# The last four pre-norms of a two-block transformer: token scale in the turn, feature scale and shift per partition, and another order of feed-forward weight splits

## The chip, the cores and the metric

The kernel runs on one core of a Trainium2 chip. The metric is device time in microseconds (us) of one execution. TensorE (PE) multiplies, VectorE (DVE) and ScalarE (ACT) work on its sums and on the activations, GpSimd (POOL) does a few scalar operations and issues small transfers, and SyncE (SP) issues the weight transfers.

## The reference

A batch of one with 256 tokens of 1024 features goes through a first block (a hybrid of convolution and matrix memory, then a mixture of 32 experts) and a second block of two layers. All is f32. The change concerns the second block, and the final norm of the first, which feeds it:

```python
def rmsnorm_2(x, g):
    xf = x.astype(jnp.float32)
    y = xf * lax.rsqrt(jnp.mean(xf * xf, axis=-1, keepdims=True) + EPS)
    return (y * g.astype(jnp.float32)).astype(x.dtype)

    for i in range(DEPTH_2):
        ...
        h = rmsnorm_2(x, norm1_g[i]) * (1.0 + scale1) + shift1
        ...                             # y: differential attention (layer 0) or grouped attention (layer 1)
        x = x + gate1 * y
        h = rmsnorm_2(x, norm2_g[i]) * (1.0 + scale2) + shift2
        x = x + gate2 * swiglu(h, f_w_in[i], f_w_out[i])

    return rmsnorm_2(x, final_g)
```

`swiglu` is silu(h W_gate) * (h W_up), then W_out, with 2816 hidden features. `scale`, `shift` and `gate` are rows of 1024 that depend on the condition, not on the token.

## The kernel before

Each engine has a queue of its own that it works through in the order of the code; semaphores join them. Activations exist in two layouts: `x` and `h` hold tokens on the partitions (two token tiles of 128, 1024 features along a row), `hT` holds features on the partitions (8 chunks of 128 features by 256 tokens). A norm is computed in the first layout and a projection needs the second.

A norm goes so: ScalarE squares a token tile and sums it (`squares`, L1361), GpSimd multiplies, adds and takes the power -0.5 (`root`, L659 and L662), VectorE multiplies by the token scale and by a row (1 + scale) * gain and then adds the shift row (`norm`, L1668 and L1671), TensorE turns 128x128 pieces against the identity (`norm_turn`, through `fill`, L790), and ScalarE copies them out of the banks into `hT` (L1355). The rows come by broadcast transfers of GpSimd (`load_mod`, `load_gain`), and `gain` (L1659) multiplies them together. Norm 2 is the final norm of the first block (L2033) and directly behind it norm 3 opens the first attention; norms 4, 5 and 6 precede feed-forward 0, attention B and feed-forward 1; norm 7 ends the program (L2217).

`by_tokens` (L878) is a projection: 8 f32 products per output of 128x512. `residual` (L1843, L1847) and `add_sums` (L1858, L1861) multiply sums by the gate row and add them to `x`, half a row at a time.

A feed-forward works on products of split numbers: every weight w is taken as a rounded high part (ScalarE's cast, L1547) plus the rest (VectorE's subtraction, L2136, which writes over the weight), and likewise the activations (`h_high`, L1534, and `h_low`, L2123); of the four products three are made. There are 11 steps of 256 hidden features. A step has a gate and an up sum (`gate_up`, L1255, 48 products each), Silu on ScalarE (L1538), its product with the up sum on VectorE (L2128 to L2131), and the product with W_out (`down_`, L1271, 24 products). The splits of the next step are made meanwhile; there are three buffers for high parts (gate, up, down). The loop covers steps 2 to 10; the last `down_` stands behind it, and its split (L1569) uses the buffer of the `down_` before it.

Weights stream through a ring of six slots in a fixed order, and a slot is loaded again when TensorE reports it used.

## Time and profile before

| | us |
|---|---|
| median of 3 runs (lowest, highest) | 1664.68 (1663.19, 1667.05) |
| the profiled execution, its own time | 1664.87 |
| its span, first to last instruction | 1662.9 |
| TensorE busy in the span | 1434.6 (86%) |
| VectorE busy | 587.1 (35%) |
| ScalarE busy | 317.8 (19%) |
| GpSimd busy | 178.8 (11%) |

A busy TensorE may be a slow one: its clock is granted at 2.4 GHz or at 1.2 GHz, and the profile gives the granted share of full speed for each stretch. The chain of waits follows the program back from its last instruction to whatever released each step; what stands in it sets the end, and everything else lay beside it. An f32 product appears as two instructions.

### The profile page before, as it was taken

To read this page: it belongs to the slowest core of one execution; us is meant where nothing else is said; L and a number is where in the kernel's file an instruction comes from. 1 tells how busy PE (TensorE), PEld (TensorE's weight loads), DVE (VectorE), ACT (ScalarE), POOL (GpSimd) and SP (SyncE) were. 2 spreads that over 40 slices of the span, in tenths; PEclk is the share of its full clock that TensorE was granted. 3 is DMA by queue.
4 is the path that set the end of the run, shared out by engine and by line. 5 is a ranking of instruction groups with operands and counts; after the bars stand their busy time and mean duration, and the time that the engine had idled before them with its cause. 6 is when DMAs were issued, how large, how long until landed. Compare 5 with 4: busy or idle time off the path is not lost.

```text
span 1662.9 us, 19013 instructions
## 1 busy us (share of the span) xinstructions
PE 1434.6 (86%) x7803; PEld 896.1 (54%) x7803; DVE 587.1 (35%) x987; ACT 317.8 (19%) x475; POOL 178.8 (11%) x242
## 2 busy tenths in 40 slices
PE   4899999687799988989888698669999796799996
PEld 1554333344655444444443244439999545389995
DVE  1335644522412111111111301645555425255554
ACT  1101000211110000000000102423333114143331
POOL 1000000002033131312211200010000100000000
PEclk7999999888799999999999799889999897989998
DMA  9889999523579999999999743024645531044620
GB/s 333 305 312 388 387 387 391 221 90 125 214 310 425 427 426 428 424 426 427 427 426 410 261 152 121 6 76 153 210 169 202 184 125 51 26 152 162 217 101 25
DMA packets 140538, 420.02 MB, mean 253 GB/s; under 512 B 5875, under 2 KB 51012, under 8 KB 123971
## 3 DMA queue, kind: packets, MB, share of 16 engines
q1 hardware_dynamic: 135906, 405.50, 63.4%
q0 software_dynamic: 4288, 12.70, 2.4%
q10 hardware_dynamic: 288, 1.05, 0.2%
q8 instruction: 39, 0.64, 0.2%
q14 instruction: 17, 0.13, 0.0%
HBM read 418.12 MB, written 1.11 MB: 252 GB/s over the span
## 4 chain that ended last, share of the span: by engine, by line
PE 59%; DMA 25%; DVE 7%; SPq 3%; ACT 3%; issue 2%; POOL 1%; DVEq 0%; POOLq 0%; ACTq 0%
DMA ring<-in_w_e_up 19%; PE bank L878 16%; PE bank L1255 15%; PE bank L1271 7%; PE bank L1054 5%; DMA ring<-in_w_in 5%; PE bank L869 3%; PE bank L825 2%; PE bank L790 2%; PE bank L1066 1%; SPq L435 1%; PE bank L1088 1%; PE bank L1040 1%; PE bank L848 1%; DMA hT<-in_qk_conv_b 1%
## 5 line engine op out<-in xcount | busy, mean ns | idle before, releaser
L878 PE MATMUL bank<-ring,hT 128*128 128x512 f32 x672 | 298.0, 605 | 7.6 <-DMA ring<-in_w_in 4.0
L1054 PE MATMUL bank<-ring,hT 128*64 128x256 f32 x2048 | 231.6, 382 | 25.3 <-DMA ring<-in_w_e_up 14.7
L878 PEld LDWEIGHTS bank<-ring,hT 128*128 128x128 f32 x672 | 129.3, 194 | 174.3 <-issue 161.3
L1255 PE MATMUL bank<-h_high,w_high_part 128*128 128x256 f32 x704 | 200.0, 284 | 13.9 <-DVE ring_low L2136 13.9
L1255 PE MATMUL bank<-h_low,w_high_part 128*128 128x256 f32 x704 | 200.2, 284 | 0.0
L1054 PEld LDWEIGHTS bank<-ring,hT 128*64 128x64 f32 x2048 | 145.1, 137 | 102.0 <-DMA ring<-in_w_e_up 24.1
L1255 PE MATMUL bank<-h_high,ring_low 128*128 128x256 f32 x704 | 199.9, 284 | 0.0
L2136 DVE TENSOR_TENSOR ring_low<-ring,w_high_part 128x2048 fp32r<-128x2048 f32 x66 | 151.0, 2292 | 88.6 <-ACT w_high_part L1547 76.7
L1255 PEld LDWEIGHTS bank<-h_high,w_high_part 128*128 128x128 f32 x704 | 135.6, 193 | 15.5 <-issue 14.7
L1088 PE MATMUL bank<-ring,phase 128*64 128x512 f32 x512 | 119.6, 609 | 19.8 <-DMA ring<-in_w_e_down 16.6
L1255 PEld LDWEIGHTS bank<-h_low,w_high_part 128*128 128x128 f32 x704 | 134.8, 191 | 0.7
L1255 PEld LDWEIGHTS bank<-h_high,ring_low 128*128 128x128 f32 x704 | 134.9, 192 | 0.0
L1547 ACT CAST w_high_part<-ring 128x2048 fp32r<-128x2048 f32 x64 | 121.1, 1899 | 60.8 <-PE bank L1271 60.8
L1999 DVE COPY hT<-bank 64x512 f32<-64x512 f32 x64 | 44.1, 689 | 165.2 <-PE bank L1088 164.8
L790 PE MATMUL bank<-ident,h 128*128 128x128 f32 x176 | 37.2, 384 | 67.1 <-DVE h L1671 37.9
L1990 DVE TENSOR_TENSOR phase<-phase,bank 128x256 f32<-128x256 f32 x32 | 13.5, 421 | 216.2 <-ACT phase L1462 216.2
L1462 ACT ACTIVATE phase<-bank 128x256 f32<-128x256 f32 x32 | 12.3, 383 | 402.8 <-PE bank L1054 402.8
L1088 PEld LDWEIGHTS bank<-ring,phase 128*64 128x64 f32 x512 | 37.6, 139 | 91.6 <-issue 91.0
L825 PE MATMUL bank<-ring,csb 128*32 128x512 f32 x576 | 69.8, 626 | 11.1 <-DMA ring<-in_w_ada 11.1
L1271 PE MATMUL bank<-w_high_part,f_high 128*128 128x512 f32 x176 | 70.4, 400 | 8.7 <-DVE ring_low L2136 8.7
L659 POOL TENSOR_SCALAR stat<-stat 128x1 f32<-128x1 f32 x16 | 8.7, 545 | 600.9 <-ACT h L1361 600.9
L790 PEld LDWEIGHTS bank<-ident,h 128*128 128x128 f32 x176 | 29.6, 199 | 78.1 <-DVE h L1671 43.7
(332 smaller groups left out, 1529.2 us busy)
## 6 DMA issues: line engine op xcount, KB each, us to landing
ring<-in_w_e_gate SPq DMA_DIRECT2D x32, 2048.0 KB, 24.2
ring<-in_w_e_up SPq DMA_DIRECT2D x32, 2048.0 KB, 23.3
ring<-in_w_e_down SPq DMA_DIRECT2D x32, 2048.0 KB, 23.2
ring<-in_ada_w SPq DMA_DIRECT2D x24, 2048.0 KB, 19.1
ring<-in_f_w_in SPq DMA_DIRECT2D x44, 1024.0 KB, 6.4
ring<-in_w_ada SPq DMA_DIRECT2D x12, 2048.0 KB, 14.9
ring<-in_f_w_out SPq DMA_DIRECT2D x22, 1024.0 KB, 5.4
ring<-in_w_in SPq DMA_DIRECT2D x10, 2048.0 KB, 19.8
```

Source lines behind the costliest of these rows:

```text
L435: sp.dma_start(dst, src).then_inc(sems[g % NS], 16)
L790: last = pe.transpose(tpb[k % 2][0:cols_, c0:c0 + rows_], src, ident[0:rows_, 0:rows_])
L825: last = pe.matmul(sc[w][32 * q:32 * q + 32, :], csb[:, v + k, :], s[:, k, :], start=(k % 2 == 0), stop=(k % 2 == 1))
L869: last = pe.matmul(o[:, b * S:(b + 1) * S], s[:, k, c0:c0 + P], hT[:, k, :], start=(k == 0), stop=(k == KC - 1))
L878: last = pe.matmul(o[:, :], lhs[:, k, t * P:(t + 1) * P], rhs[:, k, :], start=(k == 0), stop=(k == kc - 1))
L1054: last = pe.matmul(sc[0][64 * n:64 * n + 64, m * 256:(m + 1) * 256], xw[:, b % 2, k, :], s[:, k, n * 256:(n + 1) * 256], start=(k == 0), s ...
L1088: last = pe.matmul(sc[1][h0:h0 + 64, :], trs[:, j * P + 64 * n_:j * P + 64 * n_ + 64], s[:, kk, n * 512:(n + 1) * 512], start=(kk == 0), s ...
L1255: last = pe.matmul(sc[m][:, u * S:(u + 1) * S], w[z][:, k, u, :], (hhi, hlo)[y][:, k, :], start=(k == 0 and z == y), stop=(k == KC - 1 and ...
L1271: last = pe.matmul(acc[2 * t + n][:, :], (fhi, flo)[y][:, b, m, t * P:(t + 1) * P], w[z][:, m, n * 512:(n + 1) * 512], start=start and m = ...
L1547: act.copy(high(kind), unit(kind, g)).then_inc(w_high, 1)
L1999: ins = dve.tensor_copy(ysb[64 * u:64 * u + 64, u ^ (b % 2), :], sc[1][64 * u:64 * u + 64, :])
L2136: dve.tensor_tensor(unit(kind, g, ring_low), unit(kind, g), high(kind).bitcast(F32), ALU.subtract).then_inc(w_low, 1)
```

## The change

Five things are changed.

1. The scale and shift rows of the four norms 3 to 6 are loaded as rows of 128 (`vrows`, 96 of them), turned once, ahead of the output projection of the first block, and stand then as columns per feature (`vcols`); `gs` is (1 + scale) * gain for the four norms. Their broadcast rows and the rows of gain are no longer loaded.
2. `norm_feature` replaces the turning of a normed `h`: the piece of `x` itself is multiplied by a diagonal matrix `dg` that holds the token scale, as a plain f32 product, 8 for a token tile, into four banks. Then 128x256 chunks are read out of the banks with the feature scale and shift as per-partition operands: in norms 3 and 5 by ScalarE and VectorE in turn, in norms 4 and 6 by ScalarE, while VectorE rounds each chunk into `h_high`.
3. The power on GpSimd becomes a square root on ScalarE and a reciprocal on VectorE. In norms 4 to 7 the squares are summed by half rows. Norms 2 and 3 are joined: VectorE multiplies x by the final gain, and the second root is taken from that product's squares with a scale from the first.
4. The first gate/up step of a feed-forward (`first_gate_up`) makes the products without `h_low` first, and its weight splits stand ahead of the residual.
5. The split of the last `down_` goes to the gate buffer and stands between the two Silus of the last step; `add_sums` waits for each half row by itself.

The diff, cut to this:

```diff
+            pool.wait_ge(h_done, 2)
+            step(pool.memset(eps6, RMS_EPS))
+            settle()
+            pool.dma_start(vrows[0:16, :], a["norm1_g_2"].rearrange("l (c p) -> (l c) p", p=P)).then_inc(vrows_in, 16)
+            pool.dma_start(vrows[16:32, :], a["norm2_g_2"].rearrange("l (c p) -> (l c) p", p=P)).then_inc(vrows_in, 16)
+            for m in range(14, 18):
+                wait_stored(pool, m)
+            for l in range(1, 3):
+                for z in range(2):
+                    r0 = 32 * l + 16 * z
+                    pool.dma_start(vrows[r0:r0 + 16, :], mod_dram[l, 3 * z:3 * z + 2, :].rearrange("v (c p) -> (v c) p", p=P))\
+                        .then_inc(vrows_in, 16)
...
+            def norm_feature(q, src):
+
+                for t in range(TT):
+                    pe.wait_ge(dg_ready, 2 * q + t + 1)
+                    for c in range(KC):
+                        last = pe.matmul(turn_bank(q, c)[:, t * P:(t + 1) * P], src[:, t, c * P:(c + 1) * P], dg[:, t, :],
+                                         start=True, stop=True)
+                        if t == 1 and c % 2 == 1:
+                            last.then_inc(nt_full, 1)
...
+            pe.wait_ge(vrows_in, 16 * 6)
+            fill([(vrows, 0)])
...
-            norm_turn(2)
+            norm_feature(0, h)
...
+                def first_gate_up(g):
+
+                    def products(m, u, pairs, start, stop):
+                        w = (high(m), unit(m, g, ring_low))
+                        for z, y in pairs:
+                            for k in range(KC):
+                                if m == u == z == y == 0:
+                                    wait_chunk(pe, 2 * l + 1, k, "dve")
+                                last = pe.matmul(sc[m][:, u * S:(u + 1) * S], w[z][:, k, u, :], (hhi, hlo)[y][:, k, :],
+                                                 start=(start and k == 0 and z == y), stop=(stop and k == KC - 1 and y == 1))
+                                if m == u == z == y == k == 0:
+                                    pay(last)
+                        return last
+
+                    for m in range(2):
+                        ready(0, m, None)
+                        if f0:
+                            pe.wait_ge(f_done, f0 - 1 + m)
+                        products(m, 0, ((0, 0), (1, 0)), True, False)
+                    pe.wait_ge(x_low, 2 * (l + 1))
+                    for m in range(2):
+                        products(m, 0, ((0, 1),), False, True)
+                        products(m, 1, ((0, 0), (1, 0), (0, 1)), True, True).then_inc(f_full, 1)
+                    owed[0] += 1
...
-                    w = (high(2), unit(2, g, ring_low))
+                    w = (high(0 if stop else 2, True), unit(2, g, ring_low))
...
-                gate_up(0, base, 0)
+                first_gate_up(base)
...
-            squares(2)
-            squares(3)
-            to_feature_major(hT)
+            act.activation(warm, eps6, ACT.Sqrt)
+            for t in range(TT):
+                wait_x(act, 2, t)
+                act.activation(junk, x[:, t, :], ACT.Square, accum_out=stat[:, 2, t:t + 1]).then_inc(sq_done, 1)
+                act.wait_ge(sq_done, 4 + 2 * t + 1)
+                act.activation(st1[:, 0, t:t + 1], stat[:, 2, t:t + 1], ACT.Sqrt, bias=eps6, scale=1.0 / D).then_inc(root_done, 1)
+                act.wait_ge(y_ready, t + 1)
+                act.activation(mod[:, 0, :], h[:, t, :], ACT.Square, accum_out=stat[:, 3, t:t + 1]).then_inc(sq_done, 1)
+                act.wait_ge(sq_done, 4 + 2 * t + 2)
+                act.wait_ge(scale_ready, t + 1)
+                act.activation(st1[:, 1, t:t + 1], stat[:, 3, t:t + 1], ACT.Sqrt, bias=eps6, scale=st1[:, 4, t:t + 1])\
+                   .then_inc(root_done, 1)
...
+            def half_squares(n, order):
+
+                act.activation(warm, eps6, ACT.Sqrt)
+                for k, (u, t) in enumerate(order):
+                    if u == 0:
+                        act.wait_ge(x_first, TT * (n - 4) + t + 1)
+                    else:
+                        wait_x(act, n, t)
+                    act.activation(h[:, t, u * 512:(u + 1) * 512], x[:, t, u * 512:(u + 1) * 512], ACT.Square,
+                                   accum_out=st4[:, n - 4, t, u:u + 1]).then_inc(sq_done, 1)
+                    act.wait_ge(sq_done, 8 + 4 * (n - 4) + k + 1)
+                    if u == 0:
+                        act.activation(st1[:, 0, t:t + 1], st4[:, n - 4, t, 0:1], ACT.Identity, bias=eps6, scale=1.0 / D)\
+                           .then_inc(mean_half, 1)
+                    else:
+                        act.wait_ge(mean_half, TT * (n - 4) + t + 1)
+                        act.activation(st1[:, 1, t:t + 1], st4[:, n - 4, t, 1:2], ACT.Sqrt, bias=st1[:, 0, t:t + 1], scale=1.0 / D)\
+                           .then_inc(root_done, 1)
+
+            def modulate(q):
+
+                act.wait_ge(gs_ready, 1)
+                for c in (range(KC) if NORMS[q][1] else (0, 1, 4, 5)):
+                    act.wait_ge(nt_full, 4 * q + c // 2 + 1)
+                    act.activation(hT[:, c, :], turn_bank(q, c), ACT.Identity, scale=gs[:, q, c:c + 1],
+                                   bias=vcols[:, SHIFT[q] + c:SHIFT[q] + c + 1]).then_inc(ht_act, 1)
+
+            modulate(0)
...
+                half_squares(4 + 2 * l, BY_HALF)
+                modulate(2 * l + 1)
...
-                for m in range(2):
-                    silu(m, f0 + 2 * (FJ - 1) + m + 1)
                 g = base + 2 * FJ - 1
                 wait_item(act, g)
-                act.wait_ge(used_late, g - LATE)
-                act.copy(high(2), unit(2, g)).then_inc(w_high, 1)
+                silu(0, f0 + 2 * (FJ - 1) + 1)
+                act.copy(high(0, True), unit(2, g)).then_inc(w_high, 1)
+                silu(1, f0 + 2 * (FJ - 1) + 2)
 
             swiglu(0)
-            squares(5)
-            to_feature_major(hT)
+            half_squares(5, BY_TOKEN)
+            modulate(2)
...
-                    if l:
-                        dve.wait_ge(facc_full, TT * (l - 1) + t + 1)
                     for n in range(2):
+                        if l:
+                            dve.wait_ge(facc_full, 2 * TT * (l - 1) + 2 * t + n + 1)
                         s = step(dve.tensor_tensor(tmp[:, n, :], acc[2 * t + n][:, :], mod[:, 5, n * 512:(n + 1) * 512], ALU.mult))
                         settle(s)
                         xs = x[:, t, n * 512:(n + 1) * 512]
                         ins = dve.tensor_tensor(xs, xs, tmp[:, n, :], ALU.add)
                         if n == 1:
                             ins.then_inc(x_done, 1)
+                        elif l:
+                            ins.then_inc(x_first, 1)
+                    if l == 0:
+                        wait_gain(dve, 2)
+                        dve.wait_ge(x_done, TT + t + 1)
+                        dve.tensor_tensor(h[:, t, :], x[:, t, :], gvec[:, :], ALU.mult).then_inc(y_ready, 1)
...
-            gain(3, 1, 1)
+            dve.wait_ge(tp_free, 14)
+            for q in range(4):
+                ins = dve.scalar_tensor_tensor(gs[:, q, :], vcols[:, SHIFT[q] + 8:SHIFT[q] + 16], 1.0,
+                                               vcols[:, GAIN[q]:GAIN[q] + 8], ALU.add, ALU.mult)
+            ins.then_inc(gs_ready, 1)
...
+            def modulate(q):
+
+                for c in (range(KC) if NORMS[q][1] else (2, 3, 6, 7)):
+                    if NORMS[q][1]:
+                        wait_chunk(dve, q, c, "act")
+                        dve.tensor_copy(hhi[:, c, :], hT[:, c, :]).then_inc(ht_dve, 1)
+                    else:
+                        dve.wait_ge(nt_full, 4 * q + c // 2 + 1)
+                        dve.tensor_scalar(hT[:, c, :], turn_bank(q, c), gs[:, q, c:c + 1],
+                                          vcols[:, SHIFT[q] + c:SHIFT[q] + c + 1], ALU.mult, ALU.add).then_inc(ht_dve, 1)
+
+            def inverse_root(dst, t, n):
+
+                dve.wait_ge(root_done, 4 + TT * (n - 4) + t + 1)
+                now(dve.reciprocal(dst, st1[:, 1, t:t + 1]))
+
+            def norm_diag(n):
+
+                for t in range(TT):
+                    r_ = st1[:, 2, t:t + 1]
+                    inverse_root(r_, t, n)
+                    dve.tensor_scalar(dg[:, t, :], ident[:, :], r_, None, ALU.mult).then_inc(dg_ready, 1)
+
             for t in range(TT):
-                dve.wait_ge(rstd_done, TT * 2 + t + 1)
-                dve.wait_ge(x_done, TT + t + 1)
-                dve.scalar_tensor_tensor(x[:, t, :], x[:, t, :], rstd[:, 2, t:t + 1], gvec[:, :], ALU.mult, ALU.mult)\
-                   .then_inc(x_done, 1)
-            norm(3, 1, 2, True)
+                first_, third = st1[:, 2, t:t + 1], st1[:, 3, t:t + 1]
+                dve.wait_ge(root_done, 2 * t + 1)
+                now(dve.reciprocal(first_, st1[:, 0, t:t + 1]))
+                now(dve.tensor_scalar(third, first_, 1.0 / D, None, ALU.mult))
+                dve.tensor_tensor(st1[:, 4, t:t + 1], third, first_, ALU.mult).then_inc(scale_ready, 1)
+                dve.wait_ge(root_done, 2 * t + 2)
+                now(dve.reciprocal(third, st1[:, 1, t:t + 1]))
+                dve.tensor_scalar(dg[:, t, :], ident[:, :], first_, third, ALU.mult, ALU.mult).then_inc(dg_ready, 1)
+            dve.wait_ge(gs_ready, 1)
+            modulate(0)
+            for t in range(TT):
+                dve.tensor_scalar(x[:, t, :], h[:, t, :], st1[:, 2, t:t + 1], None, ALU.mult).then_inc(x_done, 1)
...
+                residual(projected, l + 1)
+                norm_diag(4 + 2 * l)
+                modulate(2 * l + 1)
+                for u in range(2):
+                    wait_chunk(dve, 2 * l + 1, 4 * u + 3, "dve")
+                    c0 = slice(4 * u, 4 * u + 4)
+                    dve.tensor_tensor(hlo[:, c0, :], hT[:, c0, :], hhi[:, c0, :].bitcast(F32), ALU.subtract).then_inc(x_low, 1)
...
-                for m in range(2):
-                    times_up((FJ - 1) % 3, m, f0 + 2 * (FJ - 1) + m + 1)
-                split(2, FJ - 1, base + 2 * FJ - 1)
+                times_up((FJ - 1) % 3, 0, f0 + 2 * (FJ - 1) + 1)
+                split(2, FJ - 1, base + 2 * FJ - 1, last=True)
+                times_up((FJ - 1) % 3, 1, f0 + 2 * (FJ - 1) + 2)
                 add_sums(l + 1)
 
-            gain(5, 2, 1)
-            swiglu(0)
-            norm(5, 2, 4, True)
+            swiglu(0, "ao")
+            norm_diag(5)
+            modulate(2)
```

In the rows that follow, `h_high` and `h_low` are the split activations, `w_high_part` and `ring_low` the split weights, and `mod` is the buffer that holds `dg`, `gs`, the columns and the small sums of the norms. First VectorE, from the residual of attention A to the first step of feed-forward 0, before:

```order
L1843 TENSOR_TENSOR part<-bank,mod 128x512 [waits gemm_full]
L1847 TENSOR_TENSOR x<-x,part 128x512 [waits gemm_free_dve]
L1668 SCALAR_TENSOR_TENSOR h<-x,rstd,mod 128x1024 [waits rstd_done,mod_in3,g_used]
L1671 TENSOR_TENSOR h<-h,mod 128x1024 [waits dve_step]
L1668 SCALAR_TENSOR_TENSOR h<-x,rstd,mod 128x1024 [waits rstd_done]
L1671 TENSOR_TENSOR h<-h,mod 128x1024 [waits dve_step]
L1659 SCALAR_TENSOR_TENSOR mod<-mod,arow 128x1024 [waits mod_in1,g_in1]
L2123 TENSOR_TENSOR h_low<-hT,h_high 128x1024 [waits x_high] x2
L2136 TENSOR_TENSOR ring_low<-ring,w_high_part 128x16x128 [waits w_high] x2
```

and in the changed kernel:

```order
L2266 TENSOR_TENSOR ring_low<-ring,w_high_part 128x16x128 [waits w_high] x2
L1938 TENSOR_TENSOR part<-bank,mod 128x512 [waits gemm_full,mod_in2]
L1942 TENSOR_TENSOR x<-x,part 128x512 [waits gemm_free_dve]
...
L1942 TENSOR_TENSOR x<-x,part 128x512 [waits gemm_free_dve]
L2150 RECIPROCAL mod<-mod 128x1 [waits root_done]
L2157 TENSOR_SCALAR mod<-ident,mod 128x128 [waits dve_step]
L2150 RECIPROCAL mod<-mod 128x1 [waits root_done]
L2157 TENSOR_SCALAR mod<-ident,mod 128x128 [waits dve_step]
L2141 CAST h_high<-hT 128x256 [waits ht_act] x8
L2283 TENSOR_TENSOR h_low<-hT,h_high 128x1024 [waits ht_dve] x2
```

The two weight splits moved from the end of the stretch to its front; the two passes over 1024 features for each tile are gone, and two reciprocals, two diagonals and eight casts stand in their place. On TensorE, the first gate/up step of feed-forward 0 in the changed kernel:

```order
L891 MATMUL bank<-mod,x 128x128 [waits dg_ready]
L891 MATMUL bank<-mod,x 128x128 x7
L1307 MATMUL bank<-h_high,w_high_part 128x256 [waits ht_dve,w_low]
L1307 MATMUL bank<-h_high,w_high_part 128x256 [waits ht_dve] x7
L1307 MATMUL bank<-h_high,ring_low 128x256 x8
L1307 MATMUL bank<-h_high,w_high_part 128x256 [waits w_low]
L1307 MATMUL bank<-h_high,w_high_part 128x256 x7
L1307 MATMUL bank<-h_high,ring_low 128x256 x8
L1307 MATMUL bank<-h_low,w_high_part 128x256 [waits x_low]
L1307 MATMUL bank<-h_low,w_high_part 128x256 x7
L1307 MATMUL bank<-h_high,w_high_part 128x256 x8
L1307 MATMUL bank<-h_high,ring_low 128x256 x8
```

Before, 16 turnings stood there, and the 96 products of the step followed with a `h_high` and a `h_low` product in alternation behind one wait. Now eight products wait for one chunk each, and the low activations come last. On ScalarE, at the end of feed-forward 0, before:

```order
L1561 COMPARE_AND_BRANCH
L1538 ACTIVATE phase<-bank 128x256 [waits f_full] x2
L1569 CAST w_high_part<-ring 128x2048 [waits ring_used_late,ring_full_late1]
L1361 ACTIVATE h,stat<-x 128x1024 [waits x_done] x2
L1355 COPY hT<-bank 128x4x128 [waits tp_full] x4
```

and in the changed kernel:

```order
L1659 COMPARE_AND_BRANCH
L1634 ACTIVATE phase<-bank 128x256 [waits f_full,ring_full_late1]
L1665 CAST w_high_part<-ring 128x2048
L1634 ACTIVATE phase<-bank 128x256 [waits f_full]
L1569 ACT_TABLE_LOAD
L1569 ACTIVATE mod<-mod 128x1
L1575 ACTIVATE h,mod<-x 128x512 [waits x_first]
L1579 ACTIVATE mod<-mod 128x1 [waits sq_done]
L1575 ACTIVATE h,mod<-x 128x512 [waits x_done]
L1583 ACTIVATE mod<-mod 128x1 [waits mean_half,sq_done]
```

The cast no longer waits for a used slot (`ring_used_late`, reported by the `down_` before it) and stands between the Silus; the squares are halves with a small operation behind each.

## Rows read from the trace of the kernel before

**Rows 1.** The chain that ended last: share of the span by engine (page, part 4).

```profile
PE 59%; DMA 25%; DVE 7%; SPq 3%; ACT 3%; issue 2%; POOL 1%; DVEq 0%; POOLq 0%; ACTq 0%
```

**Rows 2.** The chain in order of time, from the experts on: start us, us, what.

```profile
939.01 84.43 PE bank L878 x192
...
1077.13 27.75 PE bank L878 x64
...
1120.98 25.51 PE bank L1255 x192
...
1152.04 11.31 PE bank L1255 x96
...
1326.59 30.26 PE bank L878 x64
...
1459.03 25.44 PE bank L1255 x192
```

**Rows 3.** Timeline behind the experts: start us, us, engine, what [idle before <-releaser].

```profile
921.15 0.69 DVE L1858 TENSOR_TENSOR part<-bank,mod 128x512 f32<-128x512 f32 x1 [3.79 <-PE bank L1066]
...
932.09 1.23 DVE L1671 TENSOR_TENSOR h<-h,mod 128x1024 f32<-128x1024 f32 x1
```

**Rows 4.** Groups of instructions by line and form: count | busy us, mean ns of one.

```profile
L1509 ACT ACTIVATE phase<-bank,phase 128x256 f32<-128x256 f32 x32 | 14.7, 476 | 3.6 <-DVE phase L2072 3.6
...
L2084 DVE RECIPROCAL phase<-phase 128x4 f32<-128x4 f32 x8 | 1.4, 170 | 0.8 <-ACT phase L1509 0.8
...
L1965 DVE TENSOR_SCALAR phase<-ident,phase 128x128 f32<-128x128 f32 x8 | 1.7, 282 | 0.0
...
L1538 ACT ACTIVATE phase<-bank 128x256 f32<-128x256 f32 x20 | 7.7, 383 | 70.2 <-PE bank L1255 70.2
...
L1547 ACT CAST w_high_part<-ring 128x2048 fp32r<-128x2048 f32 x29 | 55.0, 1899 | 30.4 <-PE bank L1271 30.4
...
L2136 DVE TENSOR_TENSOR ring_low<-ring,w_high_part 128x2048 fp32r<-128x2048 f32 x29 | 66.4, 2292 | 37.4 <-ACT w_high_part L1547 37.4
...
L1524 ACT ACTIVATE hT<-bank,subcol 128x512 f32<-128x512 f32 x3 | 2.1, 687 | 9.8 <-PE bank L790 9.8
```

**Rows 5.** Timeline in attention A, products of 128x128 in f32.

```profile
1044.86 1.06 PE L1199 MATMUL bank<-phase 128*128 128x128 f32 x8
```

**Rows 6.** Timeline from the end of attention A to feed-forward 0.

```profile
1104.90 0.69 DVE L1843 TENSOR_TENSOR part<-bank,mod 128x512 f32<-128x512 f32 x1 [5.45 <-PE bank L878]
...
1108.83 1.09 PE L790 MATMUL bank<-ident,h 128*128 128x128 f32 x8 [3.96 <-DVE h L1671]
...
1112.09 1.97 PE L790 MATMUL bank<-ident,h 128*128 128x128 f32 x8 [2.17 <-DVE h L1671]
...
1120.98 0.55 PE L1255 MATMUL bank<-h_high,w_high_part 128*128 128x256 f32 x1 [6.92 <-DVE ring_low L2136]
```

**Rows 7.** The chain at the end of feed-forward 0.

```profile
1298.29 5.57 PE bank L1271 x24
...
1303.93 1.91 ACT w_high_part L1569
...
1308.20 4.42 PE bank L1271 x12
...
1317.48 0.70 DVE x L1861
```

**Rows 8.** Timeline, the last multiplication of the program.

```profile
1658.25 1.28 DVE L2217 SCALAR_TENSOR_TENSOR h<-x,rstd,arow 128x1024 f32<-128x1024 f32 x1 [0.93 <-POOL rstd L662]
```

**Rows 9.** ScalarE ahead of the first block's output projection.

```profile
370.42 0.58 ACT L1355 COPY hT<-bank 128x512 f32<-128x512 f32 x1 [0.27 <-PE bank L790]
```

**Rows 10.** GpSimd between the stores of modulation rows and the experts.

```profile
333.57 0.20 POOL L659 TENSOR_SCALAR phase<-phase 128x8 f32<-128x8 f32 x1 [32.29 <-DVE phase L1814]
```

**Rows 11.** Stretches of attention A: busy us of each engine, PEclk is the granted clock.

```profile
1027.00:1030.00 3.00, 2.72 (x16) 2.15 (x15) 0.00 (x0) 2.04 (x4) 0.00 (x0) 0.65 0.00 0
...
1030.00:1033.00 3.00, 2.33 (x18) 1.79 (x17) 0.15 (x1) 1.17 (x2) 0.00 (x0) 0.78 0.00 0
```

135 lines of the change are left out of this document (65 added, 70 removed).

## The prediction

> **What bounds the kernel now.** I read the chain of waits first, then the timeline at the places where the chain leaves TensorE, and last the stretches with their granted clock. Over the whole span the chain lies on TensorE for 59% and on DMA for 25% [rows 1]; the DMA part ends with the experts. Behind them no transfer ends a wait: the chain is matmuls [rows 2], broken at five places by a norm, and the reader is to see there that TensorE stands still while VectorE, ScalarE and GpSimd hand one token tile to each other. I call them N1 (experts to attention A), N2 (attention A to feed-forward 0), N3 (feed-forward 0 to attention B), N4 (attention B to feed-forward 1) and N5 (the last norm). All the terms lie there. The trace ran in 1664.87 us, 0.19 above the median of the runs, so I take the sum from it without a correction; 1.97 of it lies outside the span.
>
> **N1.** The expert sums reach VectorE at 921.15 [rows 3] and the first projection starts at 939.01 [rows 2]. After the change VectorE does the four multiply-add pairs (eight operations of 0.69), with a product of x and the final gain behind each token tile (1.23 each, priced by the addition of the same size) [rows 3]: it is through at about 929.1. Then for tile 0 three scalar operations at 0.17 to 0.28, a square root on ScalarE, a reciprocal and the scaled identity (0.28) [rows 4]: about 1.4, so TensorE starts at 930.5. The trace shows no product with a diagonal. The nearest row is a plain f32 product of the same size: 8 instructions, 4 products, 1.06 us, 0.25 each [rows 5]. TensorE has then idled for 9 us and runs at 1.2 GHz; by the two turning rows (1.97 against 1.09 [rows 6]) that is 1.8 times as long, 0.45. ScalarE's second root of tile 0 waits for a scalar of VectorE, and the squares of tile 1 are queued behind it; they, two roots and VectorE's scalars have tile 1 scaled at 933.6, half a microsecond before TensorE is through with tile 0, so 16 products take 7.2 and the projection starts at 937.8. That is 1.2 earlier, and it no longer begins at 1.2 GHz: its 192 instructions took 84.43 where three times the 64 of another projection make 83.25 [rows 2]. N1 gives 2.4; with the clock not yet back, 1.2.
>
> **N2 and N4.** Now the last projection ends at 1104.9 and the first feed-forward product is at 1120.98, at 1.2 GHz: two gate/up pairs take 25.51 [rows 2, 6] where two at 11.31 would be 22.62. They end at 1146.5. In between stand the squares, GpSimd's power, two VectorE passes of 1024, turning, two casts of the activations, and the first weight splits. The splits go ahead of the residual: ScalarE casts 2 x 1.90 and VectorE subtracts 2 x 2.29 [rows 4] from 1077 on, beside the 27.75 us of the projection [rows 2], and VectorE is done at about 1083.7, before the first residual, a quarter of those 27.75 behind 1077.1, at 1084.1. That is how I cost the moved work at nothing; without this cover the second subtraction would delay the residual, of which only the last pair ends a wait.
> After the change: last residual 1106.3; reciprocal 0.17 and scaled identity 0.28 [rows 4], TensorE at 1106.8. Tile 1's root comes meanwhile (it has until 1108.8), so 16 products at 0.25 run through to 1110.7. ScalarE takes the eight chunks from 1109.3. A 128x256 activation with a scale and a shift per partition is not in the trace: below lies the Silu (0.38), above the 512-wide one with a scale (0.69), nearest is the Exp with a bias (0.48) [rows 4]; I take 0.48 every chunk, the last at 1113.2, its cast on VectorE at 1113.5. The first eight products therefore crawl from 1110.7 to 1113.6. At 11.31/96 = 0.118 each, 24 products without the low activations last to 1116.4; VectorE needs two subtractions for these, until 1116.0, so they are just hidden. 64 more end at 1124.0. Then the new wait: the next gate weights are split after the first gate sum is full, through Silu 0.38, cast 1.90, subtraction 2.29 [rows 4] and about 0.2 of handing over, 4.8 in all. Before, 48 products (5.65) lay behind that sum, now 32 (3.8), so TensorE waits 1.0. The second pair ends at 1136.4 instead of 1146.5: 10.0 for N2. N4 has the same rows (25.44 for its first two pairs [rows 2]): 10.0. With chunks at 0.38 and 0.69, the ends are 10.8 and 8.4.
> The Trainium skill, "ScalarE: Activation LUTs", What ACT_TABLE_LOAD costs, gives 186 ns plus 0.833 per element plus 93 for each per-partition operand, with 93 overlapped: an estimate of 0.49 a chunk; by it N2 would give 9.9. By the same rule the Exp with its one such operand lasts 0.49, and the trace has 0.48.
>
> **End of both feed-forwards, N3 and N5.** After the last product of the loop TensorE waits: cast 1.91, subtraction 2.29, resumption at 1308.20, 4.3 us; its first twelve products take 4.42, some at 1.2 GHz [rows 4, 7]. With the split in the other buffer and ahead of the second Silu, both engines have it done during the last gate/up and the loop's last 5.57. The 24 products then run from 1303.9 to 1309.5, and the first sum of each tile is released three products earlier. Following VectorE's 0.69 operations from there, x is complete at 1311.8 instead of 1318.2 [rows 7]: 6.4. From x to the projection it was 8.4 (1326.59), and the projection took 30.26 against 27.75 [rows 2]. Now: reciprocal and scaled identity, TensorE at 1312.3, 16 products to 1316.2, the chunks shared by ScalarE and VectorE keep ahead of the 0.87 us that each projection product takes. N3 gives 10.4 in start and 2.5 in clock: 13.0.
> N5: the sums are complete 6.4 earlier as in N3; the second tile's root no longer passes GpSimd, and the last multiplication, which ended at 1659.5 [rows 8], ends at 1652.6. 6.9; the store behind it is unchanged.
>
> **What it adds.** Before the experts a 128x96 turn and its copy stand behind the fourth copy of the merge (0.58 for 512 columns [rows 9]), ahead of the output projection: 0.3, between 0 and 0.6. Its rows are loaded by GpSimd long before, behind a new wait for the last stores of the modulation rows; what is queued behind that wait is a root at 333.6, ahead of which GpSimd idles for 32.3 us [rows 10]. Eight broadcasts of modulation rows and four of gains go away, none of which ended a wait: 0.
>
> **The clock on resuming.** TensorE idles for 1.9 us at N2 and N4, then has 3.9 us of products, and then the crawl. In attention A the clock fell during such sparse work: 0.65 and 0.78 in two stretches of 3 us [rows 11], which is 0.57/0.5 x 3 = 3.4 us at 1.2 GHz. Of this a dense stream loses 1 - 1/1.8 = 45%, 1.5 us. Bounds: 0, and the 2.9 of today (25.51 less 22.62). I take 1.5 at N2 and N4, and 0 at N3, where products follow an idle of 2.8 without a crawl (after 4.0 idle the first turning still ran fast [rows 6]).
>
> Sum: 2.4 + 10.0 + 13.0 + 10.0 + 6.9 - 0.3 - 3.0 = 39.0. 1664.9 - 39.0 = 1625.9.
>
> **Rivals.**
> *The clock stays up* at all resumptions: 42.0 gained, 1622.9. For it speaks the shorter idle, against it the crawl.
> *The clock falls longer, at N3 too*: 3 x 2.9 lost, 33.3 gained, 1631.6. For it: today every one of these resumptions begins at 1.2 GHz.
> *The diagonal products are dear.* If one cost four turnings (1.09/8 = 0.136 each, 0.545), 16 of them would add 4.7 at N2, N3 and N4, and 8.6 at N1: 22.7 less, 1648.6. Against it stands the f32 product row at 0.25, under two turnings. In the Trainium skill, "TensorE: Matmul & The Clock Gate", Terms, the transpose mode is said to be four times faster for FP32, and "Perfetto Trace Analysis", Transposes, asks that logical transposes use it instead of a standard matmul; that rule is this rival.
> *The last split is not early* (the in-order engines reach it only behind the loop's last products): 5.7 less in each feed-forward (the 4.3, and the slow products behind it), 1637.3. Against it: both engines idle over 5 us there.
> *Slower: the splitting becomes the bound of the feed-forward stages.* Per stage VectorE has three subtractions and six operations of 256, about 9.4 us, under TensorE's 16.9 (11.31 + 5.57). If the new order left each of the 20 later stages behind, the gain is gone from 2.0 us a stage, that is when VectorE's stage reaches 18.9; at 19.3 it would be 1674. Nothing in those stages is reordered, so this has little for it.
>
> **How the numbers follow.** Forecast 0.40, clock stays 0.24, clock longer 0.22, dear products 0.04, split not early 0.04, slower 0.02; 0.02 for no change (the gain met by another wait), 0.02 for other shortfalls. The range takes the first three with the chunk prices (1.6 less or 0.8 more at two places): 1619.5 to 1632.5. A difference of 0.2%, 3.3 us, is about what a measurement can tell; all cases but the last three are beyond it: faster 0.96, same 0.02, slower 0.02.
>
> **What would show it.** Products of the diagonal at 0.25 (0.45 at N1); TensorE starting about 0.5 behind the last residual; chunks at 0.48; a gap of about 1 before the second gate/up pair; no gap before the last 24 down products; the granted clock in the first 12 us of each feed-forward. It is wrong if the projections wait for chunks, if a feed-forward stage is over 16.9, or if a table load of ScalarE lies between x and its root.

## The result, and the profile after

Four runs of the changed kernel lie between 1615.18 and 1624.86 us, median 1619.91; the kernel before beside them has 1663.93. The ratio is 0.9723, 95% interval 0.9696 to 0.9749: 44 to 46 us faster, where 39.0 were forecast. By that ratio and the 1664.68 of before the time is 1618.6, 0.9 below the low end of the range. A later set of six runs of the same kernel has a median of 1624.91 and a ratio of 0.9749 (0.9718 to 0.978), by which it is 1622.9. Over all ten runs the median is 1623.2, over 35 runs of the kernel before 1665.2: 42 us. The profiled execution took 1624.86, the slowest of its four. Its page, the busy time of TensorE and the shares of the chain that ended last:

```profile
PE 1432.5 (88%) x7868; PEld 896.0 (55%) x7868; DVE 577.4 (36%) x1021; ACT 331.2 (20%) x526; POOL 161.1 (10%) x213
...
PE 60%; DMA 25%; DVE 7%; SPq 3%; ACT 2%; issue 2%; POOL 0%; POOLq 0%; DVEq 0%; ACTq 0%
```

TensorE was nearly as busy as before (1434.6 us); of the 40.0 us by which the span is shorter (1662.9 to 1622.9), 37.9 were its idle time. GpSimd no longer stands in the chain at any of the five norms, its share fell from 1% to 0%, and ScalarE's from 3% to 2% [rows 1]. The chain behind the experts, in order of time, to be held against [rows 2 and 7]:

```profile
934.98 6.09 PE bank L891 x32
941.06 82.42 PE bank L914 x192
...
1106.17 3.94 PE bank L891 x20
1110.20 3.76 ACT hT L1591 x8
1114.33 7.02 PE bank L1307 x57
1121.65 1.91 ACT w_high_part L1643
1123.58 2.30 DVE ring_low L2266
1125.93 11.58 PE bank L1292 x96
...
1289.31 7.65 PE bank L1333 x33
1302.95 3.84 PE bank L891 x32
1306.79 27.48 PE bank L914 x64
...
1422.12 2.51 PE bank L891 x20
```

L891 is the product with the diagonal, two instructions each; L1591 the chunks; L1307 the first gate/up step; L1292 and L1333 the later gate/up and down products. At N2 ScalarE's chunks are the one piece of over 1 us that is left between two stretches of TensorE, and behind them one split (1121.65, 1123.58). At the end of feed-forward 0 (1289.31) the stall behind a cast and a subtraction [rows 7] is gone.

I compare by place, not by the whole time, because the stretch ahead of the experts moves from run to run (below). "Front" is where the experts' last product on the chain starts; the other columns are the lengths of what follows: to the first projection (N1), that projection, attention A to the end of its output projection, from there to the end of the second gate/up pair (N2), from the last down step to the projection of attention B (end, N3), that projection, N4 like N2, and the last down step with norm N5. A "fall" is TensorE's granted clock going from 2.4 to 1.2 GHz (from 1.00 to 0.50 in the rows). Attention B (85.8 to 86.4) and the steps between (151.8 in each feed-forward) are the same in all.

| kernel | front | N1 | proj. A | att. A | N2 | end, N3 | proj. B | N4 | end, N5 | behind front |
|---|---|---|---|---|---|---|---|---|---|---|
| before | 917.41 | 21.60 | 84.43 | 81.44 | 41.60 | 28.30 | 30.26 | 41.66 | 26.63 | 745.5 |
| after | 921.50 | 19.56 | 82.42 | 80.80 | 33.23 | 17.48 | 27.48 | 31.78 | 19.09 | 701.4 |
| again | 921.38 | 19.53 | 82.42 | 80.81 | 33.30 | 17.48 | 27.48 | 31.80 | 19.04 | 701.4 |
| late_split | 917.02 | 19.59 | 82.42 | 80.80 | 33.22 | 24.72 | 27.48 | 31.80 | 25.87 | 715.5 |
| turn | 922.54 | 18.17 | 83.59 | 84.46 | 32.49 | 16.61 | 28.50 | 32.15 | 19.04 | 704.5 |
| warm | 909.41 | 18.26 | 82.42 | 82.36 | 31.81 | 17.47 | 27.48 | 31.80 | 19.01 | 700.2 |
| old_order | 911.81 | 19.47 | 82.42 | 80.80 | 37.03 | 19.11 | 27.48 | 35.88 | 19.06 | 711.0 |
| halves | 916.21 | 19.60 | 82.42 | 80.80 | 32.10 | 18.98 | 27.48 | 30.70 | 19.02 | 700.7 |
| shared | 916.04 | 19.63 | 82.42 | 82.35 | 30.16 | 19.11 | 27.48 | 30.13 | 19.11 | 700.0 |
| all | 914.12 | 18.25 | 82.42 | 79.61 | 29.06 | 17.47 | 27.48 | 29.06 | 19.04 | 692.4 |
| warm_n2 | 917.32 | 19.12 | 82.42 | 81.36 | 31.78 | 17.48 | 27.48 | 31.80 | 19.10 | 700.1 |
| warm_ahead | 912.12 | 19.24 | 82.42 | 80.80 | 33.42 | 19.10 | 27.48 | 33.31 | 19.00 | 704.5 |
| split_behind | 917.61 | 19.47 | 82.42 | 80.78 | 40.49 | 19.10 | 27.48 | 37.80 | 19.03 | 716.3 |
| all_ahead | 911.48 | 18.24 | 82.42 | 80.34 | 29.07 | 17.47 | 27.48 | 29.02 | 19.02 | 692.4 |

Each row is one profile, and a difference between two rows holds as far as those two profiles. By whole times turn (median 1620.95), warm (1619.08), old_order (1625.44), halves (1617.18) and shared (1618.15) do not stand clear of the changed kernel, whose two sets have 1619.91 and 1624.91. late_split, all and all_ahead lie wholly outside its ten runs (1615.18 to 1628.46), and warm_ahead overlaps them. warm_n2 and split_behind were run once each.

### The profile page after: what moved, and what is told of

It is laid out like the page before. It is cut to its first block, busy times and chain, and to the rows that moved or that the text cites. A ratio compares the mean times of both kernels' runs of the same rounds, so it can differ in the third digit from the quotient of the medians.

```text
span 1622.9 us, 19203 instructions
## 1 busy us (share of the span) xinstructions
PE 1432.5 (88%) x7868; PEld 896.0 (55%) x7868; DVE 577.4 (36%) x1021; ACT 331.2 (20%) x526; POOL 161.1 (10%) x213
## 4 chain that ended last, share of the span: by engine, by line
PE 60%; DMA 25%; DVE 7%; SPq 3%; ACT 2%; issue 2%; POOL 0%; POOLq 0%; DVEq 0%; ACTq 0%
DMA ring<-in_w_e_up 20%; PE bank L914 16%; PE bank L1292 14%; PE bank L1333 7%; PE bank L1092 6%; DMA ring<-in_w_in 5%; PE bank L903 3%; PE bank L849 2%; PE bank L1104 2%; SPq L465 2%; PE bank L1126 1%; PE bank L1078 1%; PE bank L814 1%; PE bank L891 1%; PE bank L1307 1%
## 5 line engine op out<-in xcount | busy, mean ns | idle before, releaser
L914 PE MATMUL bank<-ring,hT 128*128 128x512 f32 x672 | 291.1, 594 | 5.9 <-DMA ring<-in_w_in 4.2
L1292 PE MATMUL bank<-h_high,w_high_part 128*128 128x256 f32 x640 | 179.5, 281 | 1.6 <-DVE ring_low L2266 1.6
L1292 PE MATMUL bank<-h_low,w_high_part 128*128 128x256 f32 x640 | 179.8, 281 | 0.0
L1292 PE MATMUL bank<-h_high,ring_low 128*128 128x256 f32 x640 | 179.6, 281 | 0.0
L1292 PEld LDWEIGHTS bank<-h_high,w_high_part 128*128 128x128 f32 x640 | 120.9, 189 | 2.8 <-DVE ring_low L2266 2.0
L1292 PEld LDWEIGHTS bank<-h_low,w_high_part 128*128 128x128 f32 x640 | 120.2, 188 | 0.7
L1292 PEld LDWEIGHTS bank<-h_high,ring_low 128*128 128x128 f32 x640 | 120.3, 188 | 0.0
L2102 DVE COPY hT<-bank 64x512 f32<-64x512 f32 x64 | 44.1, 689 | 165.2 <-PE bank L1126 164.7
L2093 DVE TENSOR_TENSOR phase<-phase,bank 128x256 f32<-128x256 f32 x32 | 13.5, 421 | 217.1 <-ACT phase L1525 217.0
L1333 PE MATMUL bank<-ring_low,f_high 128*128 128x512 f32 x176 | 69.7, 396 | 0.0
L1333 PE MATMUL bank<-w_high_part,f_low 128*128 128x512 f32 x176 | 69.5, 395 | 0.0
L1333 PE MATMUL bank<-w_high_part,f_high 128*128 128x512 f32 x176 | 68.9, 391 | 0.0
L1104 PE MATMUL bank<-hT,phase 128*128 128x512 f32 x128 | 59.2, 605 | 1.5 <-DVE hT L2102 1.5
```

The lines of the kernel that those rows point to most:

```text
L914: last = pe.matmul(o[:, :], lhs[:, k, t * P:(t + 1) * P], rhs[:, k, :], start=(k == 0), stop=(k == kc - 1))
L1104: last = pe.matmul(acc[2 * t + n][:, :], pw[:, buf, n, t * P:(t + 1) * P], ysb[:, n, :], start=start, stop=stop, skip_group_check=not (sta ...
L1292: last = pe.matmul(sc[m][:, u * S:(u + 1) * S], w[z][:, k, u, :], (hhi, hlo)[y][:, k, :], start=(k == 0 and z == y), stop=(k == KC - 1 and ...
L1333: last = pe.matmul(acc[2 * t + n][:, :], (fhi, flo)[y][:, b, m, t * P:(t + 1) * P], w[z][:, m, n * 512:(n + 1) * 512], start=start and m = ...
L2102: ins = dve.tensor_copy(ysb[64 * u:64 * u + 64, u ^ (b % 2), :], sc[1][64 * u:64 * u + 64, :])
```

## The experiments

**again.** No edit.

> The changed kernel once more, unaltered. From the start of the last product of the experts to the end of the program the profile of before took 745.5 us (917.41 to 1662.9) and that of the changed kernel 701.4 (921.50 to 1622.9), 44.1 less, where the forecast's terms behind the experts make 39.3. Theory 1, the terms were mis-sized (the clock rises during the diagonal products of N1, so that N1 gives 4.0, and the crawl at N2 and N4 does not bring the clock down): again 701.4 within 2, and over five rounds a ratio of about 0.973 to the kernel before. Theory 2, the surplus was the luck of one profile in TensorE's clock: this profile falls to 1.2 GHz at other places, the same stretch takes 704 to 707, and the ratio lies nearer 0.977. For the stretch ahead of the experts, where the profile of the changed kernel was 4.1 us later than that of before: theory 1a, it is chance (the clock between 306 and 327 us), then this one ends that stretch anywhere from 912 to 922; theory 1b, the change slows it, then again 921.5 within 1.

Behind the experts 701.4, with no place more than 0.07 from the first profile: theory 1. The surplus over the forecast is no luck of one profile, and neither are the clock falls in it, which come again where they were. Its front ended at 921.38, so this run leaves 1a open: six runs of this one kernel span 1615.8 to 1628.5, and the profiles of the next three kernels, whose front is the same code, end it at 917.0, 922.5 and 909.4. That is 1a.

**late_split.** One part undone:

```diff
                 silu(0, f0 + 2 * (FJ - 1) + 1)
-                act.copy(high(0, True), unit(2, g)).then_inc(w_high, 1)
                 silu(1, f0 + 2 * (FJ - 1) + 2)
+                act.wait_ge(used_late, g - LATE)
+                act.copy(high(2), unit(2, g)).then_inc(w_high, 1)
...
```

The subtraction on VectorE moves behind in the same way, and TensorE reads the other buffer again.

> The changed kernel with one part undone: the last weight split of each feed-forward is behind the second Silu again and in the buffer of the down product, as before the change. The forecast's price for this (the rival in which the split is not early): TensorE waits 4.3 us ahead of the last 24 down products and runs the first twelve of them partly at 1.2 GHz, 5.7 in each feed-forward, 11.4 in all. Rival: the split is hidden anyway in the changed kernel, since the norm behind it is shorter; then under 2 in all.

The chain at the end of feed-forward 0 of this kernel:

```profile
1284.85 5.57 PE bank L1333 x24
1290.44 1.91 ACT w_high_part L1667
1292.37 2.30 DVE ring_low L2267
1294.72 7.80 PE bank L1333 x21
1305.73 3.84 PE bank L891 x32
```

The stall is there as forecast, 4.3 from 1290.4 to 1294.7. But the place is 7.24 longer, and 6.78 at the other feed-forward: 14.0, not 11.4. Beyond the stall 2.5 to 2.9 are paid where the forecast had 1.4 for slow products. This part alone is a third of the 44 us behind the front.

**turn.** The products replaced by turnings, the token scale left out:

```diff
-                        last = pe.matmul(turn_bank(q, c)[:, t * P:(t + 1) * P], src[:, t, c * P:(c + 1) * P], dg[:, t, :],
-                                         start=True, stop=True)
+                        last = pe.transpose(turn_bank(q, c)[:, t * P:(t + 1) * P], src[:, t, c * P:(c + 1) * P], ident[:, :])
```

> The changed kernel with the product by the diagonal replaced by a turning against the identity in the same banks; the token scale is left out of the result, every wait is as it was. By the trace 16 diagonal products took 3.84 us at 2.4 GHz (0.24 each), and a turning of the kernel before 1.09/8 = 0.136, so 16 last 2.2. Theory A, that difference comes off at every norm: 1.7 us at N2 and N4, about 1 to 1.7 at N3 and up to 2 at N1, 5 to 7 in all. Theory B, what follows hides it: the chunks of ScalarE at 0.47 are the slower step, so that only the time to the first bank counts (10 of 16 products, 1.0 us at N2 and N4), and at N1 the second tile's scale at 937.3 sets the end: 2.5 to 4 in all. The rival of dear diagonal products (0.545 each) would want 15 and more.

Neither theory: this profile is 3.1 longer behind the experts, though each turning is cheaper (16 took 2.30 us at N2). At N1 the projection starts 1.4 earlier and then lasts 1.17 longer; at N3 0.9 earlier and 1.02 longer. Attention A lasts 3.7 longer, and none of the replaced products stands in it; it was also 1.6 longer in warm and shared, without turnings. Over the norms that hold the replaced products, with the other stretches of the table but attention A, turn is 0.5 shorter in all (230.5 against 231.0), where 2.5 to 7 was forecast. The stretches around N1, first of this kernel, where TensorE resumes at 936.02, then of the changed kernel, where it resumes at 934.98 (busy us of PE, PEld, DVE, ACT, POOL, then the granted clock, DMA share and GB/s):

```profile
938.00:940.00 2.00, 1.26 (x6) 1.26 (x7) 0.54 (x3) 0.58 (x3) 0.00 (x0) 0.50 1.06 367
940.00:942.00 2.00, 2.00 (x6) 1.18 (x5) 2.00 (x5) 1.47 (x4) 0.00 (x0) 0.50 1.31 197
942.00:944.00 2.00, 2.00 (x5) 0.84 (x4) 1.20 (x2) 0.00 (x0) 0.00 (x0) 0.76 0.68 222
```

```profile
936.00:938.00 2.00, 2.00 (x11) 2.00 (x11) 0.67 (x3) 1.03 (x3) 0.46 (x1) 0.50 1.04 399
938.00:940.00 2.00, 2.00 (x12) 2.00 (x12) 0.00 (x0) 0.29 (x1) 0.00 (x0) 0.57 1.17 313
940.00:942.00 2.00, 2.00 (x13) 1.47 (x12) 1.72 (x4) 1.67 (x4) 0.00 (x0) 1.00 0.63 115
```

In the changed kernel the clock is back at 2.4 GHz when the projection begins; with turnings it comes back 2 to 3 us into it. Most of what the shorter work saves at N1 and N3 is returned at 1.2 GHz behind it. That turnings make the kernel slower is not shown: the excess is attention A's, and the median of four runs, 1620.95, lies between the two sets of the changed kernel. The rule of the Trainium skill that made the forecast's rival of dear products, "Perfetto Trace Analysis", Transposes, gained next to nothing here: 16 products took 3.84 us, 0.24 each, and turnings in their place, though cheaper, took 0.5 us off in all.

**warm.** Products of the identity by itself where TensorE waits for the token scale:

```diff
+                for n in range((38, 6, 8, 6)[q]):
+                    pe.matmul(tpb[0][:, 0:P], ident[:, :], ident[:, :], start=True, stop=True)
                 for t in range(TT):
                     pe.wait_ge(dg_ready, 2 * q + t + 1)
```

> The changed kernel with products of the identity by itself put in where TensorE waits for the token scale (38 at N1, 6 at N2 and N4, 8 at N3, 0.24 us each); nothing else is changed. Theory 1, the idle ahead of the diagonal products is what brings the clock down: at N1 the 16 products no longer run at 1.2 GHz and the projection starts about 1.5 earlier, N2 loses its slow products (5.47 to 3.84 us), N3 and N4 stay: 2.5 to 3 us faster than the changed kernel. Theory 2, the fall at N2 does not hang on this idle: only N1's 1.5 is seen, or nothing. If the added products themselves delay the diagonal ones, each place is up to 0.3 later.

N1 is 1.3 shorter and N2 1.4, at N3 and N4 nothing moves, as theory 1 has it at each place. But attention A took 1.6 more. Its output projection and the products at N2, in the chain of this kernel:

```profile
1062.97 29.48 PE bank L916 x64
1094.34 2.51 PE bank L893 x20
```

The projection began at 1.2 GHz here (granted clock 0.50 from 1063 to 1065; in the changed kernel it was 1.00 and the projection lasted 27.75), so 1.2 of the 2.7 us are left.

**old_order.** The first gate/up step in the order of the later ones:

```diff
-                        products(m, 0, ((0, 0), (1, 0)), True, False)
+                        if m == 0:
+                            wait_chunk(pe, 2 * l + 1, KC - 1, "dve")
+                            pe.wait_ge(x_low, 2 * (l + 1))
...
+                                for z, y in LOW_IN:
```

> The changed kernel with one part undone: the first gate/up step makes its products in the order of the later steps, so that it starts only when both halves of the low activations are there. From the first chunk of ScalarE (1110.20 in the profile of the changed kernel) the second subtraction is done after 6.4 us and 96 products last 11.31, 17.7 in all, where the changed kernel needs 15.7 to the second pair. Theory A, the order is worth just that: 2.0 at N2 and N4 each, N2 35.3 and N4 33.8. Theory B, the longer idle (6.4 us behind the diagonal products) also brings the clock down, as it was before the change, at up to 2.9 each: N2 and N4 up to 4.9 longer, near 38 and 36.7.

In its chain ScalarE's first chunk is at 1100.51, and

```profile
1107.00 13.22 PE bank L1324 x96
1120.23 11.31 PE bank L1292 x96
```

the step starts 6.5 behind the chunk, as worked out, and its 96 products last 13.22, not 11.31: the clock. N2 and N4 are 3.8 and 4.1 longer, the 2.0 of the order and 1.8 to 2.1 at 1.2 GHz, between the two theories.

**halves.** The gate split of the second step in two halves:

```diff
+                    if kind == 0 and g == base + 1:
+                        act.copy(high(0)[:, :, 0, :], unit(0, g)[:, :, 0, :]).then_inc(w_half, 1)
+                        act.copy(high(0)[:, :, 1, :], unit(0, g)[:, :, 1, :]).then_inc(w_high, 1)
```

> The changed kernel with the gate split of the second step cast and subtracted in two halves of 1024, so that TensorE can start on the first half. The gap ahead of the second pair (0.82 us at 1125.1 and at 1439.6) ended with a subtraction of 2.29 behind a cast of 1.90; with halves the first is there some 1.9 us earlier, and the gap goes: 0.8 at N2 and N4 each, N2 32.4 and N4 31.0, 1.6 in all. Rival: VectorE's three operations for the Silu, which stand ahead of the subtraction, then end the wait, or the wait moves to the second half: less than 0.4 each.

N2 and N4 are 1.1 shorter each, and TensorE goes on without a gap; N3 happened to fall to 1.2 GHz (18.98). In the changed kernel the wait was the one that the forecast had put at 1.0:

```profile
1125.93 0.39 PE L1292 MATMUL bank<-h_high,w_high_part 128*128 128x256 f32 x1 [0.82 <-DVE ring_low L2266]
```

**shared.** Norms 4 and 6: each engine writes the rounded chunks of two banks at once and reads the banks again for the rest.

```diff
+                    for c in (0, 1, 4, 5):
+                        act.wait_ge(nt_full, 4 * q + c // 2 + 1)
+                        act.activation(hhi[:, c, :], turn_bank(q, c), ACT.Identity, scale=gs[:, q, c:c + 1],
...
+                    for c in (2, 3, 6, 7):
+                        dve.wait_ge(nt_full, 4 * q + c // 2 + 1)
+                        dve.tensor_scalar(hhi[:, c, :], turn_bank(q, c), gs[:, q, c:c + 1],
```

> The changed kernel with the chunks of norms 4 and 6 divided: ScalarE and VectorE each read two banks and write the rounded high activations at once, then read the banks a second time for the unrounded ones (six chunks by ScalarE, two by VectorE), and VectorE subtracts by pairs of chunks. In the changed kernel ScalarE's eight chunks take 3.76 and the first eight products of TensorE crawl behind them. Theory A, the crawl is the price: the eight chunks are there after about 2.4, the low activations of the last pair after 6.0 where they are wanted at 5.8, so N2 and N4 get 1.4 to 1.6 shorter each, about 3 in all. Theory B, the second reading delays the low activations until they set the time: gain under 0.5 each, and TensorE idles behind the first 32 products.

The timeline at N2 of this kernel (start, us, engine, line, operation):

```profile
1104.93 1.93 ACT L1595 ACTIVATE h_high<-bank,mod 128x256 fp32r<-128x256 f32 x4 [1.96 <-PE bank L893]
1105.32 1.90 DVE L2151 TENSOR_SCALAR h_high<-bank,mod 128x256 fp32r<-128x256 f32 x4 [1.83 <-PE bank L893]
1105.93 1.73 PE L1311 MATMUL bank<-h_high,w_high_part 128*128 128x256 f32 x8
...
1110.33 1.28 PE L1311 MATMUL bank<-h_low,w_high_part 128*128 128x256 f32 x8
```

The eight products that crawled over 3.3 us last 1.73, and those with the low activations follow without a gap (1.28 where 1.10 is dense). N4 is 1.65 shorter: theory A. N2 is 3.1 shorter, 1.65 of it this and the rest that its clock did not fall; attention A took 1.6 more.

**warm_n2.** As warm, with `(0, 6, 0, 0)[q]`.

> The changed kernel with six products of the identity by itself in the idle of 1.9 us ahead of N2's diagonal products and nowhere else. In four kernels so far attention A took 80.80 and N2 then had its diagonal products at 1.2 GHz for a while (33.2 where N4 took 31.8); in two others attention A took 82.36, with its output projection begun at 1.2 GHz, and N2 had none of it. Theory 1, the idle brings the clock down: attention A 80.8 as in the changed kernel, N2 31.8. Theory 2, the fall at N2 is settled by what happened ahead of the projection and not by this idle: attention A 80.8 and N2 33.2 again. Rival: the clock comes down all the same, one step later, in the eight products that crawl, N2 33.

N2 took 31.78, theory 1's number, but attention A took 81.36, which neither theory had. In the four kernels with added products there N2 never fell; in the nine profiles without them it fell in seven, not in shared, and turn's 32.49 is not clear. But in all seven profiles in which N2 fell attention A took 80.8, and in none of the six others of the changed kernel and its variants did it (79.61 to 84.46). So it is not told apart whether the added products kept the clock up at N2 or what lies ahead of it did, as theory 2 has it; shared, without added products, did not fall either.

**split_behind.** The first weight splits behind the chunks:

```diff
-                for m in range(2):
-                    split(m, base)
                 half_squares(4 + 2 * l, BY_HALF)
                 modulate(2 * l + 1)
+                for m in range(2):
+                    split(m, base)
```

> The changed kernel with one part undone: the first weight splits of each feed-forward stand behind the norm's chunks on ScalarE and VectorE, no longer ahead of the residual. The forecast costed the moved work at nothing, since the projection covers it. Worked out from the profile of the changed kernel, from ScalarE's first chunk on: chunks 3.75, cast 1.90, subtraction 2.30, so TensorE starts at 8.0; the low activations are there at 12.6, the first gate sum at 16.4, and the next split 4.6 behind it, 21.0, where it is 15.7 now: 5.3 longer at N2 and N4 each, 10.6 in all; with the clock down behind the longer idle up to 2.9 more each. Rival: VectorE and ScalarE have room for it behind the norm, under 3 each.

N2 and N4 are 7.3 and 6.0 longer, 13.3 in all, within what was worked out. The moved splits cost nothing in the changed kernel because the projection covers them; uncovered they cost more at these places than any other part undone here.

**warm_ahead.** The same kind of product in the waits ahead of the experts, as here at each head, and at two more places:

```diff
                 o = output("num", hd)
+                for _ in range(4):
+                    pe.matmul(o[:, 0:P], ident[:, :], ident[:, :], start=True, stop=True)
                 pe.wait_ge(pt_ready, hd + 1)
```

> The changed kernel with products of the identity by itself where TensorE waits between 302 and 339 us (10 ahead of the variance of the convolution, 4 ahead of each head's numerator, 24 ahead of the convolution's output). Nothing behind the experts is touched. Theory A, the spread between runs of one kernel (1615 to 1628) and the different start of the last expert product (909.4 to 922.5 in the profiles) are TensorE's clock in this stretch, which the change does not touch: with it kept up the stretch ends at 910 or earlier, the stretch behind it is 701.4 again, the times lie within 4 us of each other, and the median falls by 6 to 10. Theory B, the spread comes from the transfers: the median moves by under 2 and the spread stays.

Five runs from 1611.97 to 1618.52, median 1613.43, ratio 0.9683 (0.9661 to 0.9705). Two stretches there, first of the changed kernel, then of this one:

```profile
306.00:312.00 6.00, 6.00 (x17) 4.34 (x17) 0.00 (x0) 2.83 (x5) 1.91 (x4) 0.50 1.04 428
312.00:330.00 18.00, 12.00 (x38) 8.24 (x36) 8.70 (x27) 3.37 (x5) 0.00 (x0) 0.59 0.19 76
```

```profile
306.00:312.00 6.00, 5.79 (x32) 4.13 (x31) 3.14 (x10) 2.21 (x5) 1.91 (x4) 1.00 1.03 430
312.00:330.00 18.00, 14.98 (x102) 12.40 (x103) 13.28 (x29) 5.46 (x8) 0.00 (x0) 1.00 0.05 18
```

The granted clock is 1.00 throughout, the front ends 9.4 earlier than in the profile after (at 912.1, where theory A had 910 or earlier), and the median is 6.5 below the first set of runs, 11.5 below the second. From the start of the 32 projection products at 259 us to the next 32 at 339 it takes 79.4 to 79.5 in after, again and turn, 71.9 to 73.5 in the nine other kernels without added products there, and 70.8 in the two with them. So the clock in this stretch is up to 8.7 us of the front's spread of 13.1 in the profiles. Whole runs still spread over 6.5 us (five runs, 13.3 over ten of the changed kernel), not the 4 of theory A. Against theory A, too, the stretch behind took 704.5: N3 and N4 fell to 1.2 GHz in this profile, 1.6 and 1.5.

**all.** halves, shared and warm together, and 38 added products in the 10 us ahead of the turning of attention A's output:

```diff
+            turned()
+            for n in range(38):
+                pe.matmul(tpb[0][:, 0:P], ident[:, :], ident[:, :], start=True, stop=True)
             pe.wait_ge(o_ready, 1)
             out_turn()
```

> The two kernels with halves and with shared chunks together, the added products at N1 to N4, and 38 more such products where TensorE waits 10 us for the norm of attention A's output. If the effects add: 1.3 at N1, 1.5 at N2 (clock), 0.8 and 1.5 at N2 and N4 each, and at attention A the projection at 27.5 where it took 29.48 with the added products at N1 and N2 alone, with its turning at 2.2 where it took 3.84. Then the stretch behind the experts takes 693 to 695 us where the changed kernel takes 701.4, and the ratio to the kernel before is 0.968. Rival: the clock falls elsewhere instead, as it did ahead of that projection, and 698 or more is left.

692.4 behind the experts, 9.0 less than the changed kernel and a little under the forecast; 1610.15, ratio 0.9678 (0.9647 to 0.9708). At N2 its chain has TensorE nearly alone:

```profile
1096.29 3.84 PE bank L895 x32
1100.87 11.29 PE bank L1321 x91
1112.16 11.30 PE bank L1304 x96
```

**all_ahead.** all and warm_ahead in one kernel.

> The kernel with all the gains behind the experts (it took 692.4 there) and the added products ahead of them as well. If the two add, the last expert product starts at 910 or earlier, behind it 692.4, about 1602 us, and a ratio of about 0.962 to the kernel before. Rival: the clock's falls move on to the experts' first products or to attention A, and it stays at 1606 to 1610.

692.4 again behind the front, and 1603.76 us (1600.96 to 1608.74), ratio 0.9629 (0.9603 to 0.9655): faster than both kernels, and than the changed one by 16 to 21 us. No gain was given back; the front ended at 911.5 where 910 or earlier was expected.

## Why the prediction was right or wrong

The order of size and the places were right. The step that failed is the clock on resuming: at N4 1.5 was taken off for a fall that did not come, and at N2 the fall came at another point than forecast. N1 (1.65) and attention A (0.64) were mis-sized. The sum was 4.8 short behind the experts, and the range did not allow for what lies ahead of them.

| term | forecast | measured |
|---|---|---|
| N1 with its projection | 2.4 | 4.05 |
| attention A | 0 | 0.64 |
| N2 with its clock | 10.0 - 1.5 | 8.37 |
| end of feed-forward 0, N3, projection | 13.0 | 13.60 |
| N4 with its clock | 10.0 - 1.5 | 9.88 |
| end of feed-forward 1, N5 | 6.9 | 7.54 |
| behind the experts | 39.3 | 44.1 |

**The clock on resuming failed, in its mechanism and in one of two sizes.** The forecast let the clock fall in the crawl of the first eight products, at N2 and N4 alike, 1.5 each. The stretches at N2, and one of N4:

```profile
1106.00:1108.00 2.00, 1.83 (x12) 1.83 (x13) 0.57 (x3) 0.77 (x3) 0.61 (x1) 0.74 0.28 104
1108.00:1110.00 2.00, 2.00 (x11) 2.00 (x11) 0.00 (x0) 0.00 (x0) 0.00 (x0) 0.50 0.41 158
1110.00:1112.00 2.00, 1.98 (x15) 1.74 (x14) 0.88 (x3) 1.80 (x4) 0.00 (x0) 0.90 0.00 0
1112.00:1114.00 2.00, 1.66 (x5) 0.87 (x5) 1.20 (x6) 1.98 (x6) 0.00 (x0) 1.00 0.37 101
...
1422.00:1424.00 2.00, 1.88 (x16) 1.88 (x17) 0.52 (x3) 0.72 (x3) 0.00 (x0) 1.00 0.00 0
```

The clock falls while the diagonal products run, and in the crawl (1112 to 1114) it is back at 1.00. At N4, with the same idle of 1.9 ahead, it does not fall. So N2's sum came out right for a wrong reason, by luck, and N4 gave 1.4 more. A fall such as the forecast had in mind is in one other profile with the same crawl: in warm_ahead the 16 products of N4 took 3.84 us, the crawl ran from 1418.01 to 1421.62, and the clock fell at its end:

```profile
1418.00:1420.00 2.00, 1.78 (x7) 0.92 (x6) 1.32 (x5) 2.00 (x5) 0.00 (x0) 1.00 0.15 20
1420.00:1422.00 2.00, 1.79 (x7) 1.27 (x7) 1.68 (x4) 1.98 (x3) 0.00 (x0) 0.80 0.99 334
1422.00:1424.00 2.00, 2.00 (x12) 2.00 (x11) 1.32 (x2) 0.03 (x1) 0.00 (x0) 0.50 1.08 353
```

So the crawl can end in a fall, but it did not in the changed kernel. The size of one fall was right: 1.4 to 1.6 where the table shows one by itself (33.23 against 31.78, 19.10 against 17.48, 33.31 against 31.80). The forecast's three cases (stays up, once at N2 and N4, at N3 too) differ only in how many of the three resumptions fall, and the kernels here show none to three of them.

**N1 was mis-sized by 1.65.** TensorE started 9.7 behind the first sum, 0.4 later than forecast. But the 32 instructions took 6.09, not 7.2, since the clock rose beneath them, and the projection took 82.42, not 83.25: three times the 27.75 of [rows 2] counts three times the 0.27 by which that projection, behind an idle, is longer than one directly behind other products, as projection B is here (27.48 for the same 64 instructions).

**Attention A was put at nothing** and gave 0.64. In its two stretches of [rows 11] the clock was at 0.65 and 0.78 before and at 1.00 after; from 1033 to 1040 it was at 0.87 before and 0.76 after. Why is not shown.

**The ends** gave 0.6 more each than forecast: x was complete 13.2 behind the last down step's start, not 13.5, and the projection of attention B lasted 27.48, not 27.75; the other 0.3 at N5 is not traced. With the rival "split not early" I priced this part at 5.7; late_split measures 7.24 and 6.78.

**What held:** the diagonal product (0.25 forecast, 0.24 measured, no rival of dear products), TensorE's start 0.5 behind the last residual (1105.7 to 1106.17), the chunk (0.48 forecast, 3.75/8 = 0.47; by the Trainium skill, "ScalarE: Activation LUTs", What ACT_TABLE_LOAD costs, the estimate was 0.49), the gap ahead of the second pair (1.0 forecast, 0.82), no stall ahead of the last 24 down products, later steps at 11.31 and 5.55, and the added turn: the output projection starts 0.26 behind the end of the last copy of the merge (377.35 to 377.61), before the change 0.06 (371.00 to 371.06), so that 0.2 was added where 0.3 was forecast.

**The range failed at its low end** by leaving out the stretch ahead of the experts. With the front of before, the 44.1 would give 1620.6, inside the range; by its ratio the first set lies below it and the second inside, and that is luck. The front's 917.41 in the profile before was one draw: in profiles of kernels with the same code there it ends between 909.4 and 922.5. No row of a single profile shows that spread; the range of three runs of before (3.9 us) showed part of it. Nor do the range's ends follow from its own terms: 1622.9 less two times 0.8 is 1621.3 and 1631.6 with two times 1.6 is 1634.8, not 1619.5 and 1632.5.

What decides which resumption falls is open. At N2 the fall goes with an attention A of 80.8 us in every profile (above), and at N4 the 16 products took 3.84 us in all twelve profiles of changed kernels that have them, with and without added products; falls at N3 come in five of the nine profiles without added products or turnings there.

## What to carry to other kernels

Count every resumption of TensorE behind an idle as an event that costs its measured fall or nothing, let the range hold all counts, and work its ends out from the terms. A cheaper operation right behind an idle may be worth next to nothing: at N1 the turnings saved 1.4 us and the projection behind them lost 1.17. A useless product in the idle may be worth more than a shorter useful one: it took 1.3 us off N1. Compare changes by the stretch that they touch, and take the spread of the others from several runs.

## What was not expected of the hardware

Two profiles of one kernel agreed within 0.1 us at all places behind the experts, clock falls included, while whole runs of it differ by 13 us. The same idle of 1.9 us ahead of the same 16 products was followed by a fall at one place (5.47 us for them) and by none at the other (3.84). And in the one profile with turnings in the place of products the clock stayed low longer at N1: it was still 0.50 from 940 to 942, 4 to 6 us behind the resumption at 936.0, where with products it was at 1.00 by 5 to 7 us behind 934.98.
